# Norm and head sums on TensorE: one fp32 product each, or two float32r products over high and low parts

## The chip, the cores and the metric

One core of one Trainium2 chip runs the whole program. The metric is the device time of one execution in microseconds (us); it is given as the median of several executions. TensorE (PE in the rows), VectorE (DVE), ScalarE (ACT), GpSimd (POOL) and SyncE (SP) each work through an instruction queue of their own, in order, and meet only at semaphores.

## The reference

The program is two transformer blocks over 512 tokens of width 1024, in float32. Cut to what matters here:

```python
def rmsnorm(x, g):
    xf = x.astype(jnp.float32)
    y = xf * lax.rsqrt(jnp.mean(xf * xf, axis=-1, keepdims=True) + EPS)
    return (y * g).astype(x.dtype)
...
# second block, second layer: 16 heads of 64
k = rmsnorm(k_s, k_norm).transpose(0, 2, 1, 3)
q = rmsnorm(qg[..., :d].reshape(bsz, s_len, N_HEADS, HEAD_DIM), q_norm[j])
s = jnp.einsum('bhqd,bhkd->bhqk', q_i, k) * scale + c_i[..., None] - c[:, :, None, :]
p = jax.nn.softmax(s, axis=-1)
o = jnp.einsum('bhqk,bhkd->bhqd', p, v) * jax.nn.sigmoid(g)
```

The linear layers in between (projections, feed-forward up and down, output projections) hold nearly all of the arithmetic.

## The kernel before

**Layout.** Activations lie with features on the 128 partitions and the 512 tokens along the free axis. A linear layer is a row of "units": 128 output features, 8 blocks of the 1024 inputs (22 for the down projections). For precision each float32 operand is divided into a float32r high part and a float32r low part, and a unit runs three products per block, high by high, low by high, high by low, all in one PSUM bank: lines 1523 to 1525, 24 products for a unit of 8 blocks. ScalarE makes the weights' high part (`hi`, line 591), GpSimd the low part (`lo`, line 475), three units ahead; SyncE streams the weights in.

**Sums of squares.** A feature sum is a product with a matrix of ones, so that the sum is on every partition. At the end of a layer `residual` (VectorE, line 1275 onwards) adds the squares of each of the 8 blocks up in `SS` (line 1279) and then makes the low part `XL` (line 1282). TensorE starts the next layer's first unit block by block as these low parts come, and behind that unit `norm` (line 1538) multiplies `ONES` by `SS`; ScalarE's `rstd` makes the factor `R`. The sum is over float32 operands. There are seven such sums; the change touches those of `out`, `aout`, `down1` and `bout`.

**The heads' stage ("fa", 1475 to 1730 us).** Eight rounds p, one for each pair of heads, of four slots s. In a round the units of k, q, v and gate are computed (in round 7: q, gate, k, v), while the attention of the pair before, p - 1, runs in the gaps. The queues per slot are:

- TensorE (`round_`): `f_scores(p-1, s)` (L1748), the unit, in slots 1 and 2 (slots 1 and 3 in round 7) `f_sums` (L1792: the product of the block matrix `BLK` with the squares `SQ`, one sum for each head of 64), in slot 3 the turn of v (L1799), `f_transposes(p-1, s)` (L1760), `f_products(p-1, s-1)` (L1774).
- ScalarE: the next weights' high part (L591), `head_rstd` (L877 and L879, slots 2 and 3), the softmax exponentials `exps` (L898), in slots 0 and 1 `squared` (L870, which waits until the previous sum has been read out of `SQ`, by the semaphore `q_sum`), and `turned` (L908, transposed shares back to SBUF).
- VectorE: `mins` (L1413), `head_sums` (L1387, L1390, L1393: the refined reciprocal root of head 0 in slot 2, of head 1 in slot 3), `shares` (L1424, L1428: the softmax shares that `f_transposes` waits for), `head_done` (L1399), then the read-out of the slot's unit: `raw_head` (L1380), `value_head` (L1434) or `gate_in` (L1440). A unit may start only when the bank it shares with the unit before last has been read out (`lin_free`); the gate's unit in slot 3 so waits for `value_head` of slot 2.

Of the kernel before, what the change touches and what calls it, by code (L numbers as in the profile page):

```python
# [12 lines left out]
F32 = mybir.dt.float32  # L13
F32R = mybir.dt.float32r
ALU = mybir.AluOpType
# [3 lines left out]
P = 128  # L19
D = 1024  # L20
KB = D // P
S = 512
# [8 lines left out]
EPS = 1e-6  # L31
# [135 lines left out]
def two_blocks(nc, A, out):  # L167
# [4 lines left out]
    def fixed(name, shape, dt=F32):  # L172
        t = nc.alloc_sbuf_tensor_at(name, shape, dt, offset=top[0])
        n = 4
        for d in shape[1:]:
            n *= d
        top[0] += (n + 31) // 32 * 32
        return t
# [17 lines left out]
    R = fixed("R", [P, S])  # L196
    RM = fixed("RM", [P, M])
    SS = fixed("SS", [P, S])
    SQ = fixed("SQ", [P, S])
    TA = fixed("TA", [P, S])  # L200
    TC = fixed("TC", [P, S])
    TD = fixed("TD", [P, S])
    TE = fixed("TE", [P, S])
    ONES = fixed("ONES", [P, P])
    BLK = fixed("BLK", [P, P])
    IDN = fixed("IDN", [P, P])
    LO = fixed("LO", [P, P])
    UP = fixed("UP", [P, P])
# [5 lines left out]
    def at(name, kib, shape, dt=F32):  # L214
        n = 4
        for d in shape[1:]:
            n *= d
        assert kib * 1024 + n <= 91 * 1024
        return nc.alloc_sbuf_tensor_at(name, shape, dt, offset=zone + int(kib * 1024))
# [45 lines left out]
    FY = at("FY", 64, [P, KB, S])  # L265
    FC = at("FC", 80, [16, 3, S])
    CD = at("CD", 86, [P, 2, 2, P])
    WEH = at("WEH", 80, [P, 4, P], F32R)
    WEL = at("WEL", 82, [P, 4, P], F32R)
    KEND = (KB - 1) * P  # L270
# [35 lines left out]
    a_ready, ah_ready, al_ready = sem("a_ready"), sem("ah_ready"), sem("al_ready")  # L306
    fgate_dve, fgate_act, fc_out = sem("fgate_dve"), sem("fgate_act"), sem("fc_out")
    cb_in = [sem("cb_in0"), sem("cb_in1")]
    q_raw, q_sq, q_sum, q_rs, fg_ready = (
        sem(n) for n in ("q_raw", "q_sq", "q_sum", "q_rs", "fg_ready"))  # L310
    f_src, f_trs, f_v, f_g, f_epi = (sem(n) for n in ("f_src", "f_trs", "f_v", "f_g", "f_epi"))
    fs_full, fs_read, fp_exp, fp_ready, ft_full, ft_out, fpv, fo_free, fy = (
        sem(n) for n in ("fs_full", "fs_read", "fp_exp", "fp_ready", "ft_full", "ft_out", "fpv", "fo_free",
# [41 lines left out]
    def f_head(p, s):  # L355

        return (FK if f_name(p, s) == "k" else FQ)[:, p % 2, :]

    def f_bank(p, use):

        return LB[(O["fa"] + FA_L * p + FA_USE[p][use]) % 2]
# [107 lines left out]
    def _(pool):  # L469
# [10 lines left out]
                for j in range(per):  # L480
                    lo(U[name], j, i, per)

        for t, v in ((ONES, 1.0), (BLK, 0.0), (IDN, 0.0), (LO, 1.0), (UP, 1.0), (EPSC, EPS), (ZERO, 0.0)):
            nc.gpsimd.memset(t[:], v).then_inc(consts, 1)
        pool.wait_ge(consts, 7)
        nc.gpsimd.memset(EPSC[:, 1:2], EPS * EPS)
        nc.gpsimd.memset(BLK[0:64, 0:64], 1.0)
        pool.drain()
        nc.gpsimd.memset(BLK[64:128, 64:128], 1.0)
        pool.drain()  # L490
        nc.gpsimd.affine_select(out=IDN[:], in_=IDN[:], compare_op=ALU.not_equal, fill=1.0, base=0,
                                pattern=[[-1, P]], channel_multiplier=1)
# [88 lines left out]
    def _(act):  # L581
# [283 lines left out]
        def squared(p, s):  # L865

            act.wait_ge(q_raw, 2 * p + s + 1)
            if 2 * p + s:
                act.wait_ge(q_sum, 2 * p + s)
            A_(SQ[:], f_head(p, s), ACT.Square).then_inc(q_sq, 1)  # L870

        def head_rstd(p, s):

# [79 lines left out]
    def _(dve):  # L953
# [307 lines left out]
        def residual(name, iters, per, outs, gain, last=False, unrolled=None, banks=None):  # L1261

            v.memset(SS[:], 0.0)
            if name == "down0":
                v.memset(TC[:], 0.0)
            dve.drain()

            def body(i):
                for n in range(outs):
                    nn = i * outs + n  # L1270
                    if unrolled:
                        unrolled(nn)
                    dve.wait_ge(unit_done, i * per + (U[name] + (n + 1) * per // outs))
                    b = banks[nn] if banks else LB[(O[name] + n) % 2]
                    v.tensor_tensor(blk(X, nn), blk(X, nn), b[:], ALU.add).then_inc(lin_free, 1)  # L1275
                    if not last:
                        dve.drain()
                        dve.wait_ge(sq_ready, i * outs + (SPL[name] + n + 1))
                        v.tensor_tensor(SS[:], SS[:], SQ[:], ALU.add)
                        if name == "down0":  # L1280
                            v.tensor_tensor(TC[:], TC[:], TE[:], ALU.add)
                        v.scalar_tensor_tensor(out=blk(XL, nn), in0=blk(X, nn), scalar=col(gain, nn),
                                               in1=blk(XH, nn).bitcast(F32), op0=ALU.mult, op1=ALU.subtract)\
                            .then_inc(split_ready, 1)

            if unrolled or banks:
                for i in range(iters):
                    body(i)
            else:
                with dve.Fori(0, iters) as i:  # L1290
                    body(i)
            if not last:
                dve.wait_ge(r_ready, NORM[name] + 1)

        def up(name, l, iters, off, taps, bias):
# [81 lines left out]
        def raw_head(p, s, j):  # L1377

            dve.wait_ge(unit_done, U["fa"] + 4 * p + j + 1)
            v.tensor_tensor(f_head(p, s), f_bank(p, f_name(p, s))[:], R[:], ALU.mult).then_inc(lin_free, 1)  # L1380
            dve.drain().then_inc(q_raw, 1)

        def head_sums(p, s):

# [67 lines left out]
        def round_(p):  # L1452
            if p == FA_PAIRS:
                head_sums(FA_LAST, 1)
                head_done(FA_LAST, 1)
                values_out(FA_LAST)
                for g in range(FA_G):
                    mins(FA_LAST, g)
                    if g == 1:
                        o_split(FA_LAST - 1)  # L1460
                    shares(FA_LAST, g)
                    if g == 0:
                        o_gate(FA_LAST - 1)
                o_gate(FA_LAST)
                o_split(FA_LAST)
                return
            for s in range(4):
                if p >= 1 and s < FA_G:
                    mins(p - 1, s)
                refine = s - 2 if p < FA_LAST else 0 if s == 2 else -1  # L1470
                if refine >= 0:
                    head_sums(p, refine)
                if p >= 1 and s < FA_G:
                    shares(p - 1, s)
                if refine >= 0:
                    head_done(p, refine)
                use = FA_UNITS[p][s]
                if use in ("k", "q"):
                    raw_head(p, 1 if s else 0, s)
                elif use == "v":  # L1480
                    value_head(p, s)
                else:
                    gate_in(p, s)
                    if p < FA_LAST:
                        values_out(p)
                if p == 0 and s == 0:
                    dve.wait_ge(fgate_act, 1)
                    v.tensor_tensor(FC[:, 0, :], FC[:, 0, :], FC[:, 2, :], ALU.subtract)
                    dve.drain()
                    v.tensor_tensor_scan(FC[:, 1, :], TE[0:16, :], FC[:, 0, :], 0.0, ALU.mult, ALU.add)\  # L1490
                        .then_inc(fgate_dve, 1)
                if p >= 2 and s == 0:
                    o_gate(p - 2)
                if p == FA_LAST and s >= 2:
                    for n in range(4) if s == 2 else range(4, FA_LAST - 1):
                        o_split(n)
# [8 lines left out]
    def _(pe):  # L1505
# [22 lines left out]
        def norm(name, src, width, total):  # L1528

            if name == "x":  # L1530
                pe.wait_ge(x_sum, total)
            else:
                pe.wait_ge(split_ready, total)
            if NORM[name]:
                pe.wait_ge(r_ready, NORM[name])
            if name == "down0":
                mm(bank[6][:], ONES[:], TC[:], start=True, stop=True).then_inc(fin_sum, 1)
            mm(NB[:, 0:width], ONES[:], src, start=True, stop=True).then_inc(norm_sum, 1)

        pe.wait_ge(consts, 7)  # L1540
        pe.wait_ge(masks, 1)
# [245 lines left out]
        def f_sums(p, s):  # L1787

            use = f_name(p, s) + "s"
            pe.wait_ge(lin_free, O["fa"] + FA_L * p + FA_USE[p][use] + 1)  # L1790
            pe.wait_ge(q_sq, 2 * p + s + 1)
            mm(f_bank(p, use)[:], BLK[:], SQ[:], start=True, stop=True).then_inc(q_sum, 1)  # L1792

        def f_turn(p):

# [34 lines left out]
        def round_(p):  # L1830
# [30 lines left out]
            for s in range(4):  # L1861
                if p >= 1 and s < FA_G:
                    f_scores(p - 1, s)
                f_unit(p, s)
                use = FA_UNITS[p][s]
                if s == 1:
                    f_sums(p, 0)
                if (p < FA_LAST and s == 2) or (p == FA_LAST and s == 3):
                    f_sums(p, 1)
                if p < FA_LAST and s == 3:  # L1870
                    f_turn(p)
                if p >= 1 and s < FA_G:
                    f_transposes(p - 1, s)
                if p >= 1 and s >= 1:
                    f_products(p - 1, s - 1)

        fa_rounds(round_)

# [96 lines left out]
```

## Time and profile before

| what | value |
|---|---|
| median of 3 runs | 2143.05 us (2142.17 to 2143.53) |
| the profiled execution's own time | 2143.13 us |
| span in the profile | 2141.4 us |
| TensorE busy | 2113.4 us, 99% of the span |
| ScalarE, VectorE, GpSimd busy | 881.9, 963.2, 1209.0 us |
| granted TensorE clock, mean | 0.998 of full |

The span is from the first to the last instruction in the trace; the execution's own time is 1.7 us longer. Busy time of TensorE counts stretches in which any product is in the array. Records of products overlap: a product's record is longer than the distance to the next one, and it is the distance that counts.

### The profile page before, as it was taken

To read this page: it belongs to the slowest core of one execution; us is meant where nothing else is said; L and a number is where in the kernel's file an instruction comes from. 1 tells how busy PE (TensorE), PEld (TensorE's weight loads), DVE (VectorE), ACT (ScalarE), POOL (GpSimd) and SP (SyncE) were. 2 spreads that over 40 slices of the span, in tenths; PEclk is the share of its full clock that TensorE was granted. 3 is DMA by queue.
4 is the path that set the end of the run, shared out by engine and by line. 5 is a ranking of instruction groups with operands and counts; after the bars stand their busy time and mean duration, and the time that the engine had idled before them with its cause. 6 is when DMAs were issued, how large, how long until landed. Compare 5 with 4: busy or idle time off the path is not lost.

```text
span 2141.4 us, 29718 instructions
## 1 busy us (share of the span) xinstructions
PE 2113.4 (99%) x9884; PEld 1716.5 (80%) x9884; DVE 963.2 (45%) x1675; ACT 881.9 (41%) x1329; POOL 1209.0 (56%) x1605
## 2 busy tenths in 40 slices
PE   8999999999999999999999999999999999999999
PEld 6787877887888888888788888887777778888887
DVE  5557564334454442134445555215555555454400
ACT  5444466333443433332244344224554544434321
POOL 7454335778566565644556656556444446565653
PEclk9999999999999999999999999999999999999999
DMA  6233211333333233333333332333222223233332
GB/s 220 92 97 111 69 60 56 92 95 113 95 97 101 89 94 100 101 99 89 96 89 100 95 98 89 109 94 116 74 85 77 82 69 91 96 95 100 94 98 75
DMA packets 60827, 202.88 MB, mean 95 GB/s; under 512 B 6768, under 2 KB 6896, under 8 KB 60736
## 3 DMA queue, kind: packets, MB, share of 16 engines
q1 hardware_dynamic: 60624, 201.55, 30.8%
q8 instruction: 52, 0.85, 0.2%
q14 instruction: 39, 0.32, 0.0%
q10 hardware_dynamic: 112, 0.16, 0.0%
HBM read 199.42 MB, written 2.26 MB: 94 GB/s over the span
## 4 chain that ended last, share of the span: by engine, by line
PE 90%; DVE 4%; ACT 2%; DVEq 1%; issue 1%; DMA 0%; POOL 0%; ACTq 0%; SPq 0%; POOLq 0%
PE bank L1523 28%; PE bank L1525 27%; PE bank L1524 27%; PE bank L1774 1%; PE bank L1748 1%; PE bank L1760 1%; PE bank L1792 1%; PE bank L1567 1%; PE bank L1586 1%; DMA X<-in_x 0%; POOL WL L475 0%; PE bank L1684 0%; PE bank L1618 0%; PE bank L1606 0%; PE bank L1642 0%
## 5 line engine op out<-in xcount | busy, mean ns | idle before, releaser
L475 POOL TENSOR_TENSOR WL<-RAW,WH 128x256 fp32r<-128x256 f32 x1480 | 1146.1, 808 | 867.2 <-ACT WH L591 858.5
L1523 PE MATMUL bank<-XH,WH 128*128 128x512 f32 x1816 | 715.4, 394 | 3.4 <-DVE VN L1234 2.6
L1525 PE MATMUL bank<-XH,WL 128*128 128x512 f32 x1816 | 708.0, 390 | 0.0
L1524 PE MATMUL bank<-XL,WH 128*128 128x512 f32 x1816 | 707.5, 390 | 0.0
L591 ACT ACTIVATE WH<-RAW 128x1024 fp32r<-128x1024 f32 x366 | 383.7, 1051 | 240.7 <-PE bank L1525 238.5
L1523 PEld LDWEIGHTS bank<-XH,WH 128*128 128x128 f32 x1816 | 341.4, 188 | 83.8 <-DVE FG L1440 4.5
L1525 PEld LDWEIGHTS bank<-XH,WL 128*128 128x128 f32 x1816 | 341.2, 188 | 71.5
L1524 PEld LDWEIGHTS bank<-XL,WH 128*128 128x128 f32 x1816 | 341.5, 188 | 70.9 <-issue 1.4
L1523 PE MATMUL bank<-FH,WH 128*128 128x512 f32 x528 | 205.4, 389 | 0.0
L1524 PE MATMUL bank<-FL,WH 128*128 128x512 f32 x528 | 205.4, 389 | 0.0
L1525 PE MATMUL bank<-FH,WL 128*128 128x512 f32 x528 | 205.4, 389 | 0.0
L1275 DVE TENSOR_TENSOR X<-X,bank 128x512 f32 (+1 forms) x48 | 33.0, 687 | 295.5 <-PE bank L1525 293.9
L804 ACT ACTIVATE TD<-TC 128x512 f32<-128x512 f32 x66 | 41.8, 633 | 287.4 <-DVE TC L1031 191.2
L1031 DVE SCALAR_TENSOR_TENSOR TC<-TA,PAR,TC 128x511 f32<-128x511 f32 (+1 forms) x134 | 108.9, 813 | 22.9 <-issue 22.3
L1523 PEld LDWEIGHTS bank<-FH,WH 128*128 128x128 f32 x528 | 99.1, 188 | 20.7
L1524 PEld LDWEIGHTS bank<-FL,WH 128*128 128x128 f32 x528 | 99.1, 188 | 20.5
L1525 PEld LDWEIGHTS bank<-FH,WL 128*128 128x128 f32 x528 | 99.1, 188 | 20.4
L1300 DVE TENSOR_TENSOR TA<-bank,R 128x512 f32<-128x512 f32 x66 | 45.7, 692 | 135.1 <-PE bank L1525 123.3
L1305 DVE TENSOR_TENSOR TE<-bank,R 128x512 f32<-128x512 f32 x66 | 45.7, 692 | 108.9 <-PE bank L1525 108.9
L807 ACT ACTIVATE FH<-TA 128x512 f32 x66 | 41.8, 633 | 118.8 <-DVE TA L1309 118.8
L1311 DVE TENSOR_TENSOR FL<-TA,FH 128x512 f32 x66 | 59.2, 897 | 63.3 <-ACT FH L807 63.3
L774 ACT ACTIVATE XH<-X,PAR (+1 forms) x40 | 29.0, 725 | 135.6 <-DVE X L1275 135.6
(279 smaller groups left out, 2398.1 us busy)
## 6 DMA issues: line engine op xcount, KB each, us to landing
RAW<-in_w_up SPq DMA_DIRECT2D x132, 512.0 KB, 3.6
RAW<-in_w_att SPq DMA_DIRECT2D x50, 512.0 KB, 3.6
RAW<-in_w_down SPq DMA_DIRECT2D x48, 448.0 KB, 3.3
RAW<-in_w_fa SPq DMA_DIRECT2D x32, 512.0 KB, 3.5
RAW<-in_w_down SPq DMA_DIRECT2D x24, 512.0 KB, 3.5
RAW<-in_w_ain SPq DMA_DIRECT2D x24, 512.0 KB, 3.6
RAW<-in_w_mrg SPq DMA_DIRECT2D x15, 512.0 KB, 3.6
RAW<-in_w_mrg SPq DMA_DIRECT2D x24, 256.0 KB, 2.7
```

The costliest lines, as they stand in the source:

```text
L475: last = nc.gpsimd.tensor_tensor(WL[:, s, w], RAW[:, s, w], WH[:, s, w].bitcast(F32), ALU.subtract)
L591: A_(WH[:, s, :], RAW[:, s, :], ACT.Copy).then_inc(hi_ready, 1)
L804: A_(TD[:], TC[:], fn).then_inc(glu_ready, 1)
L807: A_(blk(FH, i * 2 + n), TA[:], ACT.Copy).then_inc(ffh_ready, 1)
L1031: last = v.scalar_tensor_tensor(out=TC[:, -d:S], in0=c[:, 0:S + d], scalar=w[k], in1=TC[:, -d:S], op0=ALU.mult, op1=ALU.add)
L1275: v.tensor_tensor(blk(X, nn), blk(X, nn), b[:], ALU.add).then_inc(lin_free, 1)
L1300: v.tensor_tensor(TA[:], LB[0 if (O[name] % 2) == 0 else 1][:], R[:], ALU.mult)\
L1305: v.tensor_tensor(TE[:], LB[1 if (O[name] % 2) == 0 else 0][:], R[:], ALU.mult)\
L1311: v.tensor_tensor(blk(FL, nn), TA[:], blk(FH, nn).bitcast(F32), ALU.subtract).then_inc(ffl_ready, 1)
L1523: mm(dst[:, 0:width], WH[:, s, w], a, start=start and k == 0, stop=False)
L1524: mm(dst[:, 0:width], WH[:, s, w], b, start=False, stop=False)
L1525: last = mm(dst[:, 0:width], WL[:, s, w], a, start=False, stop=stop and k == kc - 1)
```

## The change

Twenty sums of squares (16 of the heads, 4 norms) are no longer one product over float32 operands but two over float32r operands: the squares are rounded to a high part, and what is left is the low part. The matrices of ones (`ONER`) and of blocks (`BLK`) are now float32r. For the heads ScalarE makes the high part `SQH` behind the square, VectorE the low part `SQL` in a new step `squares_lo`; for the norms VectorE makes both parts, `SSH` and `SSL`, behind the last block, and TensorE waits for them by the new semaphore `parted`. Within the slots, the heads' sums on TensorE now stand behind the transposes and products. The norms of `x`, `mem` and `down0` keep one float32 product. New buffers lie over existing ones. On GpSimd the two matrices are written as float32 and copied, at the very start.

```diff
@@ squared (ScalarE)
-            A_(SQ[:], f_head(p, s), ACT.Square).then_inc(q_sq, 1)
+            A_(SQ[:], f_head(p, s), ACT.Square)
+            act.drain()
+            A_(SQH[:], SQ[:], ACT.Copy).then_inc(q_sq, 1)
@@ residual (VectorE), behind the last block
             if not last:
+                if name != "down0":
+                    dve.drain()
+                    v.tensor_copy(SSH[:], SS[:])
+                    dve.drain()
+                    v.tensor_tensor(SSL[:], SS[:], SSH[:].bitcast(F32), ALU.subtract).then_inc(parted, 1)
                 dve.wait_ge(r_ready, NORM[name] + 1)
@@ new function (VectorE)
+        def squares_lo(p, s):
+
+            dve.wait_ge(q_sq, 2 * p + s + 1)
+            v.tensor_tensor(SQL[:], SQ[:], SQH[:].bitcast(F32), ALU.subtract).then_inc(q_lo, 1)
@@ round_ (VectorE)
                     shares(p - 1, s)
+                if s == 1:
+                    squares_lo(p, 0)
                 if refine >= 0:
                     head_done(p, refine)
+                if s == (3 if p == FA_LAST else 2):
+                    squares_lo(p, 1)
@@ norm (TensorE)
-            mm(NB[:, 0:width], ONES[:], src, start=True, stop=True).then_inc(norm_sum, 1)
+            if name in ("x", "mem", "down0"):
+                mm(NB[:, 0:width], ONES[:], src, start=True, stop=True).then_inc(norm_sum, 1)
+            else:
+                pe.wait_ge(parted, NORM[name] - (1 if name == "out" else 2))
+                mm(NB[:], ONER[:], SSH[:], start=True, stop=False)
+                mm(NB[:], ONER[:], SSL[:], start=False, stop=True).then_inc(norm_sum, 1)
@@ f_sums (TensorE)
-            mm(f_bank(p, use)[:], BLK[:], SQ[:], start=True, stop=True).then_inc(q_sum, 1)
+            mm(f_bank(p, use)[:], BLK[:], SQH[:], start=True, stop=False)
+            pe.wait_ge(q_lo, 2 * p + s + 1)
+            mm(f_bank(p, use)[:], BLK[:], SQL[:], start=False, stop=True).then_inc(q_sum, 1)
@@ round_ (TensorE)
-                if s == 1:
-                    f_sums(p, 0)
-                if (p < FA_LAST and s == 2) or (p == FA_LAST and s == 3):
-                    f_sums(p, 1)
                 if p < FA_LAST and s == 3:
                     f_turn(p)
                 if p >= 1 and s < FA_G:
                     f_transposes(p - 1, s)
                 if p >= 1 and s >= 1:
                     f_products(p - 1, s - 1)
+                if s == 1:
+                    f_sums(p, 0)
+                if (p < FA_LAST and s == 2) or (p == FA_LAST and s == 3):
+                    f_sums(p, 1)
```

TensorE's queue in slot 1 of a middle round, from the last product of the unit to the scores of slot 2, before:

```order
L1525 MATMUL bank<-AHL,WL 128x512
L1792 MATMUL bank<-SQ,BLK 128x512
L1760 MATMUL bank<-IDN,FX 128x128 x6
L1774 MATMUL bank<-FP,FV 64x128 x8
L1748 MATMUL bank<-FK,FQ 128x256
```

and with the change (line numbers are the new file's, about 30 higher):

```order
L1553 MATMUL bank<-AHL,WL 128x512
L1793 MATMUL bank<-IDN,FX 128x128 x6
L1807 MATMUL bank<-FP,FV 64x128 x8
L1825 MATMUL bank<-SQH,BLK 128x512
L1827 MATMUL bank<-SQL,BLK 128x512
L1781 MATMUL bank<-FK,FQ 128x256
```

The sum has moved behind 6 transposes and 8 products, and is two instructions. The same holds in slot 2, with 6 products.

ScalarE's queue in slots 1 and 2 of a middle round, from the square of q (`SQ`) over the turned shares (`FP`), the weights' high part (`WH`) and the reciprocal root (`TD`) to the exponentials (`FX`), before:

```order
L870 ACTIVATE SQ<-FQ 128x512
L908 ACTIVATE FP<-bank 128x384 x2
L591 ACTIVATE WH<-RAW 128x1024
L877 ACTIVATE TD<-bank,EPSC 128x512
L879 ACTIVATE TD<-TD 128x512
L898 ACTIVATE FX,RS<-FX,NX 128x256
```

and with the change:

```order
L882 ACTIVATE SQ<-FQ 128x512
L884 ACTIVATE SQH<-SQ 128x512
L922 ACTIVATE FP<-bank 128x384 x2
L603 ACTIVATE WH<-RAW 128x1024
L891 ACTIVATE TD<-bank,EPSC 128x512
L893 ACTIVATE TD<-TD 128x512
L912 ACTIVATE FX,RS<-FX,NX 128x256
```

One copy is added, ahead of everything that follows in the queue.

VectorE's queue in slot 2, the end of the shares, `head_done` and the read-out of v into `TC`, with the change (before, the row of `SQL` is not there):

```order
L1448 RECIPROCAL RI<-RS 128x2
L1452 TENSOR_SCALAR FX<-FX,RI 128x256
L1452 TENSOR_SCALAR FX<-FX,RI 128x128
L1423 SCALAR_TENSOR_TENSOR FK<-SS,FK 128x512
L1405 TENSOR_TENSOR SQL<-SQ,SQH 128x512
L1458 TENSOR_TENSOR TC<-bank,R 128x512
```

The subtraction stands ahead of the read-out of v, on which the next unit's bank depends.

## Rows read from the trace of the kernel before

**Rows 1.** Page, part 1: busy time, share of the span, instructions.

```profile
PE 2113.4 (99%) x9884; PEld 1716.5 (80%) x9884; DVE 963.2 (45%) x1675; ACT 881.9 (41%) x1329; POOL 1209.0 (56%) x1605
```

**Rows 2.** TensorE's waits by releaser, one line: us in total, times, longest.

```profile
PE bank L1523 <- DVE TC L1434: 1.1, 1, 1.1
```

**Rows 3.** Timeline, TensorE, round 3, slots 1 and 2: start, us, what.

```profile
1574.93 1.02 PE L1792 MATMUL bank<-SQ,BLK 128*128 128x512 f32 x2
1575.79 0.82 PE L1760 MATMUL bank<-IDN,FX 128*128 128x128 f32 x6
1576.54 1.09 PE L1774 MATMUL bank<-FP,FV 128*64 128x128 f32 x16
1577.56 0.93 PE L1748 MATMUL bank<-FK,FQ 64*128 64x256 f32 x8
1578.42 0.50 PE L1523 MATMUL bank<-XH,WH 128*128 128x512 f32 x1
1578.76 0.39 PE L1524 MATMUL bank<-XL,WH 128*128 128x512 f32 x1
...
1584.00 1.02 PE L1792 MATMUL bank<-SQ,BLK 128*128 128x512 f32 x2
1584.86 0.82 PE L1760 MATMUL bank<-IDN,FX 128*128 128x128 f32 x6
1585.60 0.88 PE L1774 MATMUL bank<-FP,FV 128*64 128x128 f32 x12
1586.41 0.50 PE L1523 MATMUL bank<-AHL,WH 128*128 128x512 f32 x1
```

**Rows 4.** Timeline, ScalarE, same stretch; in brackets the idle time before and its end.

```profile
1576.05 0.63 ACT L870 ACTIVATE SQ<-FQ 128x512 f32<-128x512 f32 x1 [3.80 <-PE bank L1792]
1577.72 0.87 ACT L908 ACTIVATE FP<-bank 128x384 f32<-128x384 f32 x2 [1.04 <-PE bank L1774]
...
1579.43 0.69 ACT L877 ACTIVATE TD<-bank,EPSC 128x512 f32<-128x512 f32 x1
```

**Rows 5.** Timeline, VectorE, same stretch.

```profile
1580.85 0.69 DVE L1387 SCALAR_TENSOR_TENSOR SS<-bank,TD 128x512 f32<-128x512 f32 x1 [1.04 <-ACT TD L879]
...
1583.76 0.55 DVE L1428 TENSOR_SCALAR FX<-FX,RI 128x256 f32<-128x256 f32 x2
...
1584.46 0.55 DVE L1428 TENSOR_SCALAR FX<-FX,RI 128x256 f32<-128x256 f32 x2
1584.93 0.68 DVE L1399 SCALAR_TENSOR_TENSOR FK<-SS,FK 128x512 f32<-128x512 f32 x1
1585.53 0.68 DVE L1434 TENSOR_TENSOR TC<-bank,R 128x512 f32<-128x512 f32 x1
```

**Rows 6.** ScalarE, 1717 to 1720 us, groups by line; VectorE line 1309: ns min/median/max.

```profile
L846 ACT ACTIVATE AHL<-FY 128x512 fp32r<-128x512 f32 x4 | 2.2, 630 | 0.0
...
L1309 DVE TENSOR_TENSOR TA<-TE,TD x66: 691/783/1282, 578.5 to 2019.4; 128x512 f32<-128x512 f32 x66
```

**Rows 7.** Timeline, GpSimd, 1576 to 1594 us.

```profile
1588.47 3.28 POOL L475 TENSOR_TENSOR WL<-RAW,WH 128x256 fp32r<-128x256 f32 x4 [5.57 <-ACT WH L591]
```

**Rows 8.** Timeline, ScalarE, round 0, slot 1.

```profile
1482.31 0.63 ACT L870 ACTIVATE SQ<-FQ 128x512 f32<-128x512 f32 x1 [0.91 <-PE bank L1792]
```

**Rows 9.** Timeline, TensorE, round 7, slot 2.

```profile
1713.89 0.39 PE L1525 MATMUL bank<-XH,WL 128*128 128x512 f32 x1
...
1715.01 0.55 PE L1760 MATMUL bank<-IDN,FX 128*128 128x128 f32 x3 [0.15 <-DVE FX L1428]
```

**Rows 10.** Timeline at two norms (behind `out`, behind `bout`): last low part, sum.

```profile
568.86 0.75 DVE L1282 SCALAR_TENSOR_TENSOR XL<-X,PAR,XH  x1
571.09 1.02 PE L1538 MATMUL bank<-SS,ONES 128*128 128x512 f32 x2
1781.41 1.23 DVE L1282 SCALAR_TENSOR_TENSOR XL<-X,PAR,XH 128x512 fp32r<-128x512 f32 x1
1783.51 1.02 PE L1538 MATMUL bank<-SS,ONES 128*128 128x512 f32 x2
```

More of the change, by code:

```diff
@@ L198, in two_blocks @@
     SS = fixed("SS", [P, S])
+    at_sq = top[0]
     SQ = fixed("SQ", [P, S])
+    at_ta = top[0]
     TA = fixed("TA", [P, S])
@@ L202, in two_blocks @@
     TD = fixed("TD", [P, S])
+    at_te = top[0]
     TE = fixed("TE", [P, S])
-    ONES = fixed("ONES", [P, P])
-    BLK = fixed("BLK", [P, P])
+    SSH = nc.alloc_sbuf_tensor_at("SSH", [P, S], F32R, offset=at_sq)
+    SSL = nc.alloc_sbuf_tensor_at("SSL", [P, S], F32R, offset=at_te)
+    ONER = fixed("ONER", [P, P], F32R)
+    ONES = ONER[:].bitcast(F32)
+    BLK = fixed("BLK", [P, P], F32R)
     IDN = fixed("IDN", [P, P])
@@ L267, in two_blocks @@
     CD = at("CD", 86, [P, 2, 2, P])
+    SQH = at("SQH", 88, [P, S], F32R)
+    SQL = nc.alloc_sbuf_tensor_at("SQL", [P, S], F32R, offset=at_ta)
     WEH = at("WEH", 80, [P, 4, P], F32R)
@@ L308, in two_blocks @@
     cb_in = [sem("cb_in0"), sem("cb_in1")]
-    q_raw, q_sq, q_sum, q_rs, fg_ready = (
-        sem(n) for n in ("q_raw", "q_sq", "q_sum", "q_rs", "fg_ready"))
+    q_raw, q_sq, q_lo, q_sum, q_rs, fg_ready = (
+        sem(n) for n in ("q_raw", "q_sq", "q_lo", "q_sum", "q_rs", "fg_ready"))
+    parted = sem("parted")
     f_src, f_trs, f_v, f_g, f_epi = (sem(n) for n in ("f_src", "f_trs", "f_v", "f_g", "f_epi"))
@@ L481, in los @@
                     lo(U[name], j, i, per)
-        for t, v in ((ONES, 1.0), (BLK, 0.0), (IDN, 0.0), (LO, 1.0), (UP, 1.0), (EPSC, EPS), (ZERO, 0.0)):
-            nc.gpsimd.memset(t[:], v).then_inc(consts, 1)
+        for t, v in ((TA[:, P:2 * P], 1.0), (TA[:, 0:P], 0.0), (IDN[:], 0.0), (LO[:], 1.0), (UP[:], 1.0), (EPSC[:], EPS), (ZERO[:], 0.0)):
+            nc.gpsimd.memset(t, v).then_inc(consts, 1)
         pool.wait_ge(consts, 7)
         nc.gpsimd.memset(EPSC[:, 1:2], EPS * EPS)
-        nc.gpsimd.memset(BLK[0:64, 0:64], 1.0)
+        nc.gpsimd.memset(TA[0:64, 0:64], 1.0)
         pool.drain()
-        nc.gpsimd.memset(BLK[64:128, 64:128], 1.0)
+        nc.gpsimd.memset(TA[64:128, 64:128], 1.0)
+        pool.drain()
+        nc.gpsimd.tensor_copy(BLK[:], TA[:, 0:P])
+        nc.gpsimd.tensor_copy(ONER[:], TA[:, P:2 * P])
         pool.drain()
```

## The prediction

> **What bounds the kernel now.** I read the page first: TensorE is busy 99% of the span [rows 1], so time is won or lost where TensorE's own queue gets shorter or where it has to wait. Then its waits: in the heads' stage there are two kinds, 1.1 us once for the read-out of v in round 0 [rows 2], and a few tenths for the shares in round 7 [rows 9]. So nothing regular is waited for. The question is how near to lateness the other engines are. For that I laid the timelines of TensorE, ScalarE and VectorE for one middle round side by side [rows 3 to 5]. There is one chain to see: the sum of k's squares is issued at 1574.93, the square of q starts at 1576.05 because it waits for that sum, ScalarE then works without a pause except 1.04 us (waiting for the products) until the reciprocal root is out and VectorE starts `head_sums` at 1580.85, the shares of the first head end at 1583.76 + 0.55 = 1584.31, and TensorE takes them up at 1584.86. The spare time of that chain is 0.5 us. A delay at its head beyond that comes out on TensorE.
>
> **What TensorE's queue gains.** A sum over float32 takes 1575.79 - 1574.93 = 0.86 us [rows 3]. A float32r product costs the distance in a unit: from 1578.42 to 1584.00 there are 24, 5.58 us, of which the first has 0.34 instead of 0.23 [rows 3], so 0.11 for coming out of float32 work and 0.227 for each. Two are 0.45: 0.41 less. In slot 1 the sum now stands between float32 products and float32 scores, so that it pays the 0.11 itself, and the scores perhaps as much for the new change of kind (an estimate from that 0.11): gain 0.2. In slot 2 the unit that follows is float32r and only hands its 0.11 over: gain 0.4. In sum: 7 x 0.2 + 9 x 0.4 for the heads and 4 x 0.41 for the norms, 6.6 us, if nobody has to wait.
>
> The Trainium skill ("FP8 and Floating Point Precision", TensorE Precision Notes) has true FP32 as four passes through the array. Taken as four float32r products it would be 0.91 us and the gain in the queue 0.45 instead of 0.41, 1 us more over all sums; the trace has two records and 0.86 us, and I go by the trace.
>
> **What a middle round loses.** I follow the chain with the change, from the same unit end at 1574.93 [rows 3 to 5].
>
> 1. TensorE: transposes 0.75, products 1.02, then the sum 0.11 + 0.45: issued out at 1577.26. Before, it was out at 1575.79 and the square started 0.26 later, so the square of q now starts at 1577.52, not 1576.05.
> 2. ScalarE: the square with the drain 0.70 (0.63, and 0.07 for the drain: the root starts at 1579.43, takes 0.69 and, as a second step of the square's size, 0.63, and is seen at 1580.85 [rows 4, 5], with 0.03 for the semaphore), then the copy to float32r. Such a copy of 128x512 is in rows 6: four in 2.2 us, 0.55 each. `turned` starts at 1578.77 instead of 1577.72, and the products that it needs are done by then. The 1.04 us of pause is used up and 1.05 us of delay is left. Behind it nothing pauses [rows 4], so the root, `head_sums` and the shares are all 1.05 later.
> 3. VectorE: `head_sums` at 1581.90, shares of the first head ready at 1585.36, of the second 0.70 later (the two L1428 rows) at 1586.06.
> 4. TensorE is there earlier: sum out 1577.26, scores 0.86, unit 5.58, so at 1583.70. It starts the first transposes at 1585.42: 1.7 us of waiting. The second three follow at 1586.12 and end at 1586.49; the products take 0.81 (1585.60 to 1586.41), to 1587.30.
> 5. VectorE: `head_done` at 1585.98, `squares_lo` at 1586.58. A subtraction of two 128x512 in SBUF is 0.69 at the least, 0.78 in the middle and 1.28 at the most [rows 6]. GpSimd is idle before 1588.47 for 5.57 us, so from 1582.90 (1584 with the chain's delay) [rows 7], so I take 0.69: low part at 1587.33. Read-out of v from 1587.19 to 1587.88.
> 6. TensorE: the sum of q 1587.30 to 1587.75, but the gate's unit needs the bank of v: 1587.94. Before: 1586.41 [rows 3]. Loss 1.53.
>
> In slots 3 and 0 I find no further loss. The root of head 1 has the gate's unit over it (5.5 us), and the copy of slot 0 (0.7 us on ScalarE) and the low part of k in slot 1 have the unit of q; if that cover were gone, each would cost what it lasts, 0.7 us a round. Six rounds have this shape (1 to 6): **6 x 1.53 = 9.2 us**.
>
> The Trainium skill (GPSIMD Engine Reference, Specifications) says that GpSimd shares its SBUF interfaces with VectorE instructions that have two SBUF inputs; the subtraction is one. The spread from 0.69 to 1.28 for one and the same shape agrees. Its worst case stands below as a rival.
>
> **Round 0** has no attention beside it, so the chain is bare: the wait for v of 1.1 us [rows 2] is its end already. The square of q starts later by the read-out of q, which has the first `squares_lo` in front of it (about +0.45 on 1482.31 [rows 8]), then + 0.70 for drain and copy, and + 0.8 (GpSimd active) for the second `squares_lo` ahead of the read-out of v: **+1.9 us** on the gate's unit.
>
> **Round 7** has the square of its second head in slot 2, behind the exponentials, so no delay at the chain's head; there the root waits for `turned`, which comes earlier since the products do. Slot 1 gains 0.2. The second three transposes of slot 2 could follow the unit's last product by 0.23 + 0.37, at 1714.49, and start at 1715.01 [rows 9]: 0.5 of waiting goes; the last sum 0.4: **-1.1 us**.
>
> **Norms.** Behind the last low part come drain, copy, drain, subtraction: 0.1 + 0.5 (as L1428 in size) + 0.1 + 0.69, with 0.06 for the semaphore 1.45 us. Behind `out` the low part ends at 569.61 and the parts are there at 571.06, the sum stood at 571.09 [rows 10]: no wait, and the other two (`aout`, `down1`) have the same or more room. Behind `bout` it ends at 1782.64, the parts are there at 1784.09 and the sum stood at 1783.51: 0.6 of waiting. 0.6 - 4 x 0.41 = **-1.0 us**. The factor comes at most 0.6 later there, with a whole unit (5.5 us) over it. GpSimd's two copies of 128x128 at the very start stand ahead of the first weights and cost nothing as long as those come later.
>
> **Sum**: 9.2 + 1.9 - 1.1 - 1.0 = +9.0 us on the profiled execution's own 2143.13 us: **2152.1 us**. Its time is 0.08 us from the median, so the same number stands against that.
>
> **Rivals.**
>
> - *It gains.* If the chain had the room to take the copy and the move, the 6.6 us of queue time would be the result less the 0.6 at `bout`: 2137.1 us. It needs 1.05 us of room ahead of the transposes; the trace shows 0.5. This is the case on the other side. It decides at the transposes of slot 2: with a delay under about 0.5 us it wins. Chance 0.08.
> - *The chain gives less.* If the pair of float32r products is seen sooner by ScalarE than the 0.26 us behind its issue, or the copy is shorter, the whole chain moves up. With 0.9 us less delay the loss of a round is 0.6: 6 x 0.6 + 1.9 - 1.1 - 1.0 = 3.4, 2146.5 us. For it: both figures are from other instructions than the new ones. Against it: they are 0.26 and 0.55 us, so that even both halved give 0.4. Chance 0.12.
> - *Contention.* The subtraction at 1.28 everywhere and also the shares or `head_sums` lengthened by GpSimd, whose low parts start 1 us later: 0.59 more in each of 7 rounds and at `bout`: + 4.7, 2156.8 us. Against it: GpSimd's gap of 5.6 us. Chance 0.12.
> - *The change does nothing* would need sums that are still float32; the order of the instructions shows two products each, so I give this no chance of its own.
>
> My forecast has 0.68.
>
> **How the numbers follow.** A measurement of this kernel tells about 0.2% (4.3 us) from no change. Forecast and contention lie above 2147.3 and are slower: 0.80. The rival with the smaller loss lies within 0.2%: 0.12. The gain: 0.08. The forecast's own range goes from 2149.5 (shorter copy, round 0 at +1) to 2154.5 (subtraction at 0.95). The range of 8 in 10 leaves out the gain and half of the smaller loss: 2146.5 to 2157.
>
> **What would show it.** In the changed kernel's profile: waits of TensorE's L1793 for the shares, 6 times about 1.7 us and 6 times 0.3; waits of the unit (L1551) for the read-out of v, about 0.2 in rounds 1 to 6 and 3 in round 0; middle rounds of 34.0 us instead of 32.5; ScalarE's copy of 0.6 us and `turned` without a wait in slot 1; the sum pair 0.45 us long. At the norms no wait except 0.6 us behind `bout`. The prediction is wrong if the transposes of slot 2 don't wait, or if the waits sit elsewhere: at the low part (`SQL`), or at the scores of slot 0.

## The result and the profile after

The changed kernel takes 2152.97 us in the median (2152.75 to 2154.35, 5 runs) against 2143.05 us (2142.17 to 2143.53): ratio 1.0048, 95% interval 1.0034 to 1.0063. It is slower by 10 us, half a percent, and the interval leaves out a ratio of 1; 2152.1 was forecast.

Page of the changed kernel, as in [rows 1]; TensorE is busy 2.4 us less in a span 9.9 us longer:

```profile
span 2151.3 us, 29785 instructions
PE 2111.0 (98%) x9884; PEld 1715.1 (80%) x9884; DVE 981.0 (46%) x1699; ACT 891.2 (41%) x1345; POOL 1211.9 (56%) x1607
```

TensorE's waits in the changed kernel (us in total, times, longest). The 1.1 us for the read-out of v [rows 2] is gone. For the shares there were two waits of 0.15 us, one in round 7 [rows 9] and one in the output projection:

```profile
PE bank L1760 <- DVE FX L1428: 0.3, 2, 0.2
```

The first of them is gone, the second is still there, and twelve new ones have come, two in each of rounds 1 to 6. The waits for low parts, `SQL` in round 0 and `SSL` at the norm behind `bout`, are new as well:

```profile
PE bank L1793 <- DVE FX L1452: 9.5, 13, 1.4
...
PE bank L1827 <- DVE SQL L1405: 3.3, 2, 2.9
...
PE bank L1570 <- DVE SSL L1311: 0.4, 1, 0.4
```

Round 3 with the change lies 5 us later than in [rows 3 to 5]. TensorE, slots 1 and 2 (start, us, what; in brackets idle time and its end):

```profile
1580.11 0.81 PE L1793 MATMUL bank<-IDN,FX 128*128 128x128 f32 x6
1580.86 1.09 PE L1807 MATMUL bank<-FP,FV 128*64 128x128 f32 x16
1581.88 0.50 PE L1825 MATMUL bank<-SQH,BLK 128*128 128x512 f32 x1
1582.22 0.40 PE L1827 MATMUL bank<-SQL,BLK 128*128 128x512 f32 x1
1582.55 0.93 PE L1781 MATMUL bank<-FK,FQ 64*128 64x256 f32 x8
...
1590.59 0.55 PE L1793 MATMUL bank<-IDN,FX 128*128 128x128 f32 x3 [1.40 <-DVE FX L1452]
1591.29 0.55 PE L1793 MATMUL bank<-IDN,FX 128*128 128x128 f32 x3 [0.15 <-DVE FX L1452]
1591.76 0.88 PE L1807 MATMUL bank<-FP,FV 128*64 128x128 f32 x12
1592.57 0.50 PE L1825 MATMUL bank<-SQH,BLK 128*128 128x512 f32 x1
1592.91 0.39 PE L1827 MATMUL bank<-SQL,BLK 128*128 128x512 f32 x1
```

ScalarE and VectorE in the same stretch:

```profile
1582.71 0.63 ACT L882 ACTIVATE SQ<-FQ 128x512 f32<-128x512 f32 x1 [4.59 <-PE bank L1827]
1583.41 0.63 ACT L884 ACTIVATE SQH<-SQ 128x512 fp32r<-128x512 f32 x1
1583.95 0.86 ACT L922 ACTIVATE FP<-bank 128x384 f32<-128x384 f32 x2
1584.69 1.06 ACT L603 ACTIVATE WH<-RAW 128x1024 fp32r<-128x1024 f32 x1
1585.63 0.69 ACT L891 ACTIVATE TD<-bank,EPSC 128x512 f32<-128x512 f32 x1
```

```profile
1587.06 0.69 DVE L1411 SCALAR_TENSOR_TENSOR SS<-bank,TD 128x512 f32<-128x512 f32 x1 [2.16 <-ACT TD L893]
...
1589.98 0.55 DVE L1452 TENSOR_SCALAR FX<-FX,RI 128x256 f32<-128x256 f32 x2
...
1591.75 0.68 DVE L1405 TENSOR_TENSOR SQL<-SQ,SQH 128x512 fp32r<-128x512 f32 x1
1592.35 0.68 DVE L1458 TENSOR_TENSOR TC<-bank,R 128x512 f32<-128x512 f32 x1
```

Set 1580.11 equal to 1574.93, the end of q's unit. The square of q then starts at 1577.53 (1576.05 before), `turned` at 1578.77 (1577.72) with no pause ahead of it, `head_sums` at 1581.88 (1580.85), the first shares end at 1585.35 (1584.31). The unit of v started at 1583.41, is issued out after 5.6 us at 1589.0, and the transposes start at 1590.59. That is 1.6 us of waiting counted from the issue; the 1.40 in the row counts from the end of the last record. The forecast had 1.7.

Where 9.9 us of span come from, read off as the shift between the two traces at the first product of a unit:

| stretch | shift | forecast |
|---|---|---|
| start to 80 us (no changed sum in it) | -0.5 | 0 |
| norms of `out`, `aout`, `down1` | -1.2 | -1.2 |
| norm of `bout` | +0.2 | +0.2 |
| round 0, to the start of the gate's unit | +2.3 | +1.9 |
| the gate's unit of round 0 | +1.6 | 0 |
| rounds 1 to 6 | +8.6 | +9.2 |
| round 7 and the output projection | -1.2 | -1.1 |

The gate's unit of round 0 is no wait. TensorE's granted clock is half (1.2 GHz instead of 2.4) for 3.4 us there. (The rows of the table add up to 9.8; the span grew by 9.9.) In each row below, of the changed kernel: the stretch, its length, TensorE busy, weight loads, VectorE, ScalarE, GpSimd, the granted clock, DMA share, GB/s:

```profile
1487.00:1490.00 3.00, 0.17 (x1) 0.17 (x1) 2.92 (x4) 0.87 (x1) 3.00 (x3) 1.00 0.83 305
1490.00:1492.00 2.00, 1.90 (x6) 1.30 (x7) 0.59 (x2) 1.32 (x2) 2.00 (x4) 0.79 0.84 213
1492.00:1494.00 2.00, 2.00 (x6) 1.52 (x6) 1.93 (x3) 0.00 (x0) 1.61 (x3) 0.50 0.42 117
1494.00:1497.00 3.00, 3.00 (x14) 2.44 (x13) 0.84 (x2) 0.00 (x0) 0.00 (x0) 0.91 0.91 314
```

TensorE waited for the low part ahead of that (the 2.9 us above), and its unit of 24 products took 7.2 us instead of 5.6. The -0.5 at the start is in part the same thing the other way: the trace of before has such a stretch at 72.8 us, in code that the change doesn't touch and behind a wait of 2.6 us that both kernels have; the trace of the changed kernel has none there, -1.6 us. Against it stand +1.1 us from the first 21 us: the first product starts at 9.44 instead of 9.04, behind a later landing of the first weights, and eight products that took 2.03 us before take 2.70. The changed kernel's two copies on GpSimd are done at 3.0 us, and in the run "parts in place", which has them too, the first product starts at 9.07; so they are not the cause of the 0.4. The rows are those of the kernel before:

```profile
60.00:72.00 12.00, 9.10 (x57) 6.89 (x52) 7.46 (x21) 6.16 (x15) 4.20 (x6) 1.00 0.37 121
72.00:77.00 5.00, 5.00 (x17) 3.93 (x16) 2.21 (x11) 1.20 (x4) 1.48 (x3) 0.66 0.35 105
```

### The profile page after: what moved, and what is told of

The parts are those of the page before. It is cut to its first block, busy times and chain, and to the rows that moved or that the text cites. A ratio compares the mean times of both kernels' runs of the same rounds, so it can differ in the third digit from the quotient of the medians.

```text
span 2151.3 us, 29785 instructions
## 1 busy us (share of the span) xinstructions
PE 2111.0 (98%) x9884; PEld 1715.1 (80%) x9884; DVE 981.0 (46%) x1699; ACT 891.2 (41%) x1345; POOL 1211.9 (56%) x1607
## 4 chain that ended last, share of the span: by engine, by line
PE 88%; DVE 4%; ACT 3%; DVEq 2%; issue 1%; ACTq 1%; DMA 0%; POOL 0%; SPq 0%; POOLq 0%
PE bank L1551 27%; PE bank L1552 27%; PE bank L1553 27%; PE bank L1807 1%; PE bank L1793 1%; PE bank L1781 1%; PE bank L1600 1%; PE bank L1619 1%; ACT WH L603 0%; DMA X<-in_x 0%; POOL WL L484 0%; PE bank L1717 0%; PE bank L1651 0%; PE bank L1639 0%; DVE SS L1417 0%
```

## Experiments

Every run is compared with the kernel before on the same chip in the same job. Round length below is the distance between the first products of slot 0's unit in rounds 3 and 4 of the profiled execution, which has full clock in both: 32.46 us before, 33.93 us with the change. The executions of one kernel spread over up to 4 us, and each half-clock stretch costs 1.6 us of that, so the round length tells apart what the totals blur.

**The norms alone.** Heads' sums as before:

```diff
-            mm(f_bank(p, use)[:], BLK[:], SQH[:], start=True, stop=False)
-            pe.wait_ge(q_lo, 2 * p + s + 1)
-            mm(f_bank(p, use)[:], BLK[:], SQL[:], start=False, stop=True).then_inc(q_sum, 1)
+            mm(f_bank(p, use)[:], BLK[:].bitcast(F32), SQ[:], start=True, stop=True).then_inc(q_sum, 1)
```

(no copy, no low part, sums behind the unit again)

> The four norms in parts, the heads' sums as before (one float32 product, old place). Theory: the norms gain 0.41 us each in TensorE's queue and give back about 0.6 behind bout: 1 us faster than before, 2142.1, with one new wait of about 0.4 us for the low part behind bout and no other. Rival (the parts are late behind every norm): four waits, 2144 or more.

Measured: 2141.78 us against 2143.31 (ratio 0.9995, interval 0.9986 to 1.0004), a span of 1.5 us less with 0.3 of that from a round whose waits vary. The total can't be told from no change; the trace shows each of three norms 0.41 to 0.45 us shorter and the wait at the fourth as in the changed kernel. There is one new wait and not four, so by the trace the first theory holds.

**The move alone.** The heads' sums are the same float32 products as before, but behind transposes and products; the norms are as changed:

> The heads' sums stay one float32 product of undivided squares (no copy, no low part), but stand behind the transposes and products; norms as changed. Theory (the chain from k's sum over the square of q, the root and the shares has half a us of room): the move alone delays the chain by 0.64 us beyond what ScalarE's pause swallows, and TensorE, which is there earlier, waits about 1 us for the shares in slot 2; rounds 1 to 6 grow by 1.2 to 1.3 us, 2149 in all. Rival (the copy and the subtraction cost, the place is harmless): 2142, no longer rounds.

Measured: 2150.41 us (ratio 1.0038, interval 1.0024 to 1.0052), round 33.95 us. TensorE in slot 2 of round 3:

```profile
1584.64 0.55 PE L1787 MATMUL bank<-IDN,FX 128*128 128x128 f32 x3 [0.72 <-DVE FX L1450]
1585.34 0.55 PE L1787 MATMUL bank<-IDN,FX 128*128 128x128 f32 x3 [0.15 <-DVE FX L1450]
1585.82 0.88 PE L1801 MATMUL bank<-FP,FV 128*64 128x128 f32 x12
1586.62 1.12 PE L1819 MATMUL bank<-SQ,BLK 128*128 128x512 f32 x2
```

The move by itself makes the whole loss of a round, 1.5 us, with not one instruction added in it. Of it 1.2 to 1.3 were expected, all from the wait. In the trace 1.3 are in slot 2: counted from issue to issue, TensorE waits 0.9 for the first shares, and the six transposes take 0.4 more because the second head's shares come later. The other 0.2 is in slot 1: a float32 sum between products and scores takes 1.05 us to the next product instead of 0.86.

**Parts in place.** Sums behind the unit again, low parts where the change has them:

```diff
                 use = FA_UNITS[p][s]
+                if s == 1:
+                    f_sums(p, 0)
+                if (p < FA_LAST and s == 2) or (p == FA_LAST and s == 3):
+                    f_sums(p, 1)
```

(cut: the same four lines are taken away behind `f_products`)

> As the changed kernel, but the heads' sums stand where they stood before, right behind the unit; low parts as in the change. Theory: the chain to the shares is no later than in the kernel before, but head 1's low part stands behind shares and head_done, so TensorE now waits at it, some 2.1 us in each of rounds 1 to 6 in front of the transposes; rounds grow by 1.6 us, 2153.5, the same as the change. Rival (the place of the sums alone makes the loss): 2138 to 2143. If waits of 2 us or more bring the half clock, up to 1.6 us more for each, 2163 at most.

Measured: 2156.67 us (ratio 1.007, interval 1.0056 to 1.0084), round 34.25 us. TensorE, slot 2 of round 3:

```profile
1589.05 0.39 PE L1825 MATMUL bank<-SQH,BLK 128*128 128x512 f32 x1
1591.33 0.50 PE L1827 MATMUL bank<-SQL,BLK 128*128 128x512 f32 x1 [1.89 <-DVE SQL L1405]
1591.66 0.82 PE L1793 MATMUL bank<-IDN,FX 128*128 128x128 f32 x6
```

So with the low part behind the shares, the place of the sum doesn't help: the wait is at `SQL` instead of at the shares, 1.9 us where that was 1.4 and 0.15. The round grew 1.8 us, 0.2 more than expected, 1 us over the six. The other 2 us of the total fit, roughly, the half clock that its profile shows: 6.8 us from 1487 us, in round 0, and once in round 5 (35.85 us for that round).

**Parts in place, low parts in idle time.**

```diff
             for s in range(4):
+                if s == (3 if p == FA_LAST else 2):
+                    squares_lo(p, 1)
                 if p >= 1 and s < FA_G:
                     mins(p - 1, s)
+                if s == 1:
+                    squares_lo(p, 0)
```

(and taken away where they stood; sums behind the unit)

> All sums in parts, but the heads' sums back behind the unit, and the low parts made where VectorE is idle: that of head 0 in slot 1 between mins and shares, that of head 1 at the start of slot 2 (slot 3 in round 7). Theory: the sums are seen 1.4 us earlier, ScalarE's pause takes the copy, TensorE doesn't wait 1.4 us in slot 2 and keeps most of the 0.41 us of each sum: rounds of about 31.9 us, 2136 to 2139 in all, faster than both kernels. Rival (parts cost more than they give wherever they stand): 2145 or more.

Measured: 2139.2 us (ratio 0.9985, interval 0.9976 to 0.9994), round 31.99 us. Faster than both kernels, and just above the 2136 to 2139 that were expected: slot 1 keeps its 0.40 us, slot 2 next to nothing.

**Low parts in idle time, sums still behind.**

> As the changed kernel with the sums behind the transposes and products, but both low parts made in VectorE's idle time, ahead of the shares (head 0) and at the start of slot 2 (head 1). Theory: the subtraction costs nothing in rounds 1 to 6, they stay at 34.0 us with the same waits for the shares; only round 0 gains as in the run that changed it alone: 2150.4. Rival (VectorE's subtraction is part of the loss): rounds 0.5 us or more shorter, 2147 or less.

Measured: 2149.87 us (ratio 1.0035, interval 1.0022 to 1.0049), round 33.89 us, the waits for the shares 9.0 us in all, 1.4 the longest. In rounds 1 to 6 the subtraction costs nothing (0.04 us a round), as the first theory said.

**Only slot 1 undone.** k's sum behind its unit, with its low part ahead of the shares; the sum of slot 2 stays behind:

> As the changed kernel, but k's sum in slot 1 back right behind the unit (with its low part made ahead of the shares), while the sum of slot 2 stays behind transposes and products. Theory: only the move in slot 1 delays the chain to the shares; with it undone, the wait for the shares falls from 1.4 to about 0.3 us and rounds 1 to 6 go from 33.94 to 32.5 us. Rival (the move in slot 2 holds half of the loss): rounds of 33.2 us or more. In all about 2144, with round 0's long wait and its half clock still there.

Measured: 2144.43 us (ratio 1.0009, interval 1.0 to 1.0018), round 32.50 us. TensorE's waits: the long one for the shares is gone, and the 2.9 us for the low part in round 0 is still there.

```profile
PE bank L1827 <- DVE SQL L1405: 3.2, 2, 2.9
...
PE bank L1793 <- DVE FX L1452: 2.4, 13, 0.2
```

Undoing the move in slot 1 takes back 1.43 of the 1.47 us of a round, so that move carries most of the loss. Slot 2, whose sum and low part still stand behind, isn't free: with both slots in place and the low parts in idle time a round is 31.99 us, 0.5 less than here. In its profile no half clock follows the 2.9 us.

**The copy doubled.**

```diff
             A_(SQH[:], SQ[:], ACT.Copy)
+            act.drain()
+            A_(SQH[:], SQ[:], ACT.Copy).then_inc(q_sq, 1)
```

> As the changed kernel, with ScalarE's copy to the high part done twice (the same result). Theory: ScalarE's delay in slot 1 is on the path from its first tenth on, so the waits for the shares grow from 1.4 to 2.0 us and rounds 1 to 6 by 0.6 us each, round 0 too: 2157.2. Rival (ScalarE still has room in slot 1 and VectorE's own queue makes the loss): 2153 to 2154.

Measured: 2162.13 us (ratio 1.0094, interval 1.0079 to 1.011), round 34.58 us, 0.65 more; the longest wait for the shares 2.1 us. ScalarE's queue in slot 1 is on the path, and the second copy costs all that it lasts, as expected. Of the 5 us beyond the expected 2157.2 one is in round 0, whose waits for the two parts grew from 3.3 to 4.9 us in all, where 0.6 more was expected. Another part is half clock: its profile has four such stretches, one in each of rounds 1 and 5 right behind the 2.1 us wait (36.1 us for those rounds). The stretch of round 1:

```profile
1520.00:1524.00 4.00, 1.76 (x9) 1.03 (x8) 3.70 (x10) 1.36 (x7) 1.67 (x2) 1.00 0.29 81
1524.00:1529.00 5.00, 5.00 (x25) 3.79 (x25) 1.95 (x4) 3.02 (x5) 1.59 (x3) 0.66 0.10 42
```

**Round 0 alone.** Head 1's low part ahead of head 0's root, in round 0 only:

> As the changed kernel, but in round 0 alone the low part of head 1 is made ahead of the work on head 0's root. Theory: the 2.9 us for which TensorE waits for that low part become about 2.2 us for the read-out of v; the unit behind it starts 1.2 us earlier, and if the half clock that the changed kernel shows for 3.4 us behind that wait follows from the long idle time, it goes and gives 1.6 us more: 2150.2. Rival (the half clock is there whatever stands before it): 1.2 us, 2151.8, with the same stretch of half clock.

Measured: 2150.36 us (ratio 1.0035, interval 1.0022 to 1.0049), 2150.2 expected. The wait became 1.8 us, at the read-out of v, the gate's unit started 8.04 us after the unit of v instead of 9.42, so 1.4 earlier (1.2 expected), and from it to the next unit there are 7.17 us as in the kernel before, not 8.80: full clock. That the long wait brings the half clock isn't settled by it: in the run with only slot 1 undone the same 2.9 us had full clock behind it.

**The chain shortened.** Sums in place, low parts in idle time, and in slot 2 the shares ahead of the root (diff cut to that):

```diff
 # ScalarE
+                if p >= 1 and s == 2:
+                    exps(p - 1, s)
                 if p < FA_LAST and s >= 2:
                     head_rstd(p, s - 2)
 # VectorE
-                if refine >= 0:
-                    head_sums(p, refine)
                 if p >= 1 and s < FA_G:
                     shares(p - 1, s)
+                if refine >= 0:
+                    head_sums(p, refine)
```

(`head_done` of slot 2 moves behind the read-out of the slot's unit)

> As the version with sums in place and low parts in idle time, and in slot 2 also ScalarE's exponentials ahead of head 0's root, VectorE's shares ahead of the root's work, and the read-out of v ahead of head_done. Theory: in that version the chain through the root to the shares and to the read-out of v is the bound of slot 2 and eats the second 0.41 us; with it out of the way rounds come to 31.6 us, round 0 gains 0.6 in its wait: 2136.5. Rival (another queue binds too, the weights or the sum's bank): no better than 2139.2.

Measured: 2136.1 us against 2141.66 (ratio 0.9973, interval 0.9961 to 0.9984), round 31.63 us: 0.4% faster than the kernel before. The wait for the read-out of v in round 0 is 0.9 us. None for the shares is left in the rounds; the 0.15 us in the output projection is there in every kernel. The first products of two rounds, and ScalarE between (the exponentials now ahead of the root, no pause):

```profile
1559.61 0.50 PE L1555 MATMUL bank<-XH,WH 128*128 128x512 f32 x1
...
1591.24 0.50 PE L1555 MATMUL bank<-XH,WH 128*128 128x512 f32 x1
```

```profile
1573.57 0.63 ACT L882 ACTIVATE SQ<-FQ 128x512 f32<-128x512 f32 x1 [2.95 <-DVEq L1402]
1574.27 0.63 ACT L884 ACTIVATE SQH<-SQ 128x512 fp32r<-128x512 f32 x1
...
1576.69 0.51 ACT L912 ACTIVATE FX<-FX,NX 128x256 f32<-128x256 f32 x1
...
1578.45 0.68 ACT L891 ACTIVATE TD<-bank,EPSC 128x512 f32<-128x512 f32 x1
```

Here the square of q no longer waits for k's sum but for q's own read-out, and the 0.41 us of both sums stay: 32.46 - 31.63 = 0.83.

## Why the prediction was right, and where it was not

- **What bounds it.** Held. TensorE is the bound where nothing is waited for, and the chain from k's sum over the square of q to the shares had 0.5 us of room. The run with the move alone shows that the places in the queue, set against this room, make the loss, and not the added work.
- **The queue's gain.** The pair in slot 1 took 0.67 us (1581.88 to 1582.55) against 0.86, a gain of 0.2 as said. In slot 2 it took 0.57 (1592.57 to 1593.14): there it comes behind float32 products too and pays the 0.11, of which the unit after it saves 0.05 (its first product takes 0.28 instead of 0.33), so the gain is 0.34 where 0.4 was forecast. Step 6 had counted 0.45 for it and 0.19 for a wait for the read-out of v behind it. There is no such wait: the pair ends at 1593.14, the read-out at 1593.03.
- **A middle round**, steps 1 to 5: square +1.48 (1.47 forecast), `turned` and all behind it +1.05 (1.05), shares ready +1.04 (1.05), subtraction 0.68 (0.69). The distance of a round grew 1.47, forecast 1.53. Of the wait of 1.6 us only 0.5 is the chain's delay beyond its room. The other 1.05 is that TensorE comes earlier: the sum of q (0.86) no longer stands ahead of the transposes, and slot 1 is 0.19 shorter. What the round loses is then 1.6, and 0.43 for the second head's shares, and 0.57 for the pair that now stands behind the wait, less 0.86, 0.19 and 0.05. The sum of six is 8.6 instead of 9.2, since round 5, which had a wait of its own before (32.76 us), grew by 1.2 and the rest by 1.5.
- **The reason for the loss in a round** was told as one chain with the copy and the move together. The runs divide it: with float32 sums the move costs 1.5 us; with parts it costs 33.89 - 31.99 = 1.9. The copy adds 0.65 when it is doubled, but the round of the move alone (33.95) is as long as that of the change (33.93), so the first copy and the shorter sums balance.
- **Round 0.** The term was too small: 2.3 instead of 1.9. The two subtractions took 0.89 and 1.21 us with GpSimd at work; the second had been put at 0.8. The wait is where I did not put it: 2.9 us at the low part (L1827), in the middle of the pair, not 3 us at the unit for the read-out of v. Both have the same end, and I had named a wait at `SQL` as a sign against me.
- **The clock.** What failed outright is the step that the forecast lacks. A stretch of half clock was worth +1.6 us in round 0, and its absence at 72.8 us -1.6, with +1.1 from the first 21 us. Together with round 0 (+0.4), the middle rounds (-0.6) and round 7 (-0.1) the misses add up to +0.8. That the total of 2152.1 came within 1 us is in part luck: single terms missed by up to 1.6.
- **Norms** -1.0 (forecast -1.0; the wait at `bout` is 0.57 us from issue to issue, forecast 0.6), **round 7** -1.2 (-1.1): held.
- **Rivals.** The gain was not reached because the room is 0.5 us; the run with sums in place and low parts in idle time shows what it takes. The smaller loss needed a chain about 0.9 us less late; the shares were 1.04 later. Contention was seen, 1.22 us for head 0's subtraction in slot 1, but there it is covered by q's unit, as assumed. The Trainium skill (GPSIMD Engine Reference, Specifications) has VectorE instructions with two SBUF inputs share GpSimd's SBUF interfaces; 0.68 us beside an idle GpSimd and 1.21 beside a busy one agree.

## What to carry to other kernels

Before making a product of the bound engine cheaper or moving it back in that engine's queue, follow its result through the other engines' queues to the next thing that the bound engine waits for, and write down the room: here 0.5 us of room met a delay of 1.05 us, a product that had stood ahead of the wait was moved behind it, and a saving of 0.8 us a round (what the last experiment keeps) became a loss of 1.5. A helper's work (here the low part) belongs where its engine idles, not behind the longest step. And when totals spread by more than the effect, measure the distance of one round at full clock in the trace.

## What the runs showed of the hardware beyond that

Stretches of 3.4 us at half clock (1.2 GHz), each 1.6 us dear, come and go between executions of the same code: at 72 and 373 us, behind waits of 2.6 and 1.8 us, both are in the profiles of the kernel before and of five experiments, one of the two in those of the changed kernel and of the doubled copy, and neither in those of the move alone, of parts in place and of round 0 alone. The waits of 1.9 to 2.1 us that two experiments have in every round had such a stretch behind it in one and in two of six rounds. What decides it stays open.

A float32 sum of 128x512 takes 0.86 us of TensorE's queue behind a unit and 1.05 between products and scores; a float32r product takes 0.227, and 0.11 more behind float32 work. The copy to float32r took ScalarE 0.63 us (0.54 to the next) and VectorE 0.43.
